# Feature tiles of the normed input on a step of 1,032 bytes instead of 1,024, beginning 32 bytes sooner

**Profile.** One profiled execution on the slowest core, in us unless ns is written; L12 is line 12 of the kernel. 1 busy time (PEld: TensorE's weight loads), 2 busy tenths in 40 slices (PEclk: granted clock), 3 DMA queues, 4 the chain that ended last, 5 costly groups with the idle time before them and its releaser, 6 DMA issues.

```text
span 1525.8 us, 22008 instructions
## 1 busy us (share of the span) xinstructions
PE 1449.4 (95%) x8752; PEld 1240.3 (81%) x8752; DVE 1117.4 (73%) x1816; ACT 774.8 (51%) x1071; POOL 70.5 (5%) x82
## 2 busy tenths in 40 slices
PE   5899979999999999999999999999999999999998
PEld 5888756899888889777899888856786678799987
DVE  6798867799777757666886566999986765566653
ACT  3765656445433645444655434556556545354442
POOL 0000000000000000000000001830011000000000
PEclk8999999999999999999999999999999999999999
DMA  9866533689677543336566555433334343345551
GB/s 386 330 232 261 221 131 122 230 343 367 244 304 301 188 157 139 138 117 241 180 248 241 175 214 193 149 119 113 136 128 176 111 165 111 110 166 194 194 193 55
DMA packets 42517, 298.56 MB, mean 196 GB/s; under 512 B 4656, under 2 KB 4912, under 8 KB 7472
## 3 DMA queue, kind: packets, MB, share of 16 engines
q1 hardware_dynamic: 39984, 283.52, 50.3%
q0 software_dynamic: 1568, 8.39, 1.5%
q10 hardware_dynamic: 864, 5.24, 1.0%
HBM read 292.94 MB, written 4.19 MB: 195 GB/s over the span
## 4 chain that ended last, share of the span: by engine, by line
PE 47%; DVE 20%; PEld 15%; issue 7%; ACT 6%; DMA 3%; PEldq 1%; POOL 0%; SPq 0%; DVEq 0%; ACTq 0%
PE ps L1063 20%; PE ps L1071 13%; PEld ps L1063 8%; PEld ps L1071 7%; DVE ring_at_lo L1391 6%; ACT w_hi L1377 3%; DMA ring_at<-stream 2%; PE ps L1126 2%; DVE ring_at L1240 2%; PE ps L2702 1%; DVE arena_at L2273 1%; PE ps L3384 1%; DMA mask_bits<-masks 1%; PE ps L1101 1%; DVE arena_at L3269 1%
## 5 line engine op out<-in xcount | busy, mean ns | idle before, releaser
L1391 DVE TENSOR_TENSOR ring_at_lo<-ring_at,w_hi 128x2048 fp32r<-128x2048 f32 x210 | 477.0, 2274 | 167.3 <-ACT w_hi L1377 166.8
L1377 ACT ACTIVATE w_hi<-ring_at 128x2048 fp32r<-128x2048 f32 x210 | 397.5, 1898 | 174.1 <-PE ps L1063 117.0
L1063 PE MATMUL ps<-w_hi,arena_at_lo 128*128 128x512 f32 x1104 | 301.5, 395 | 5.4 <-DVEq L4569 4.7
L1063 PEld LDWEIGHTS ps<-w_hi,arena_at_lo 128*128 128x128 f32 x1104 | 204.6, 188 | 47.8 <-DVEq L4569 5.1
L1071 PE MATMUL ps<-h_hi,w_hi 128*128 128x256 f32 x1344 | 220.4, 286 | 10.4 <-DVE ring_at_lo L1391 6.7
L1071 PE MATMUL ps<-hT_at_lo,w_hi 128*128 128x256 f32 x1344 | 211.4, 279 | 0.0
L1071 PE MATMUL ps<-h_hi,ring_at_lo 128*128 128x256 f32 x1344 | 211.3, 279 | 0.0
L1071 PEld LDWEIGHTS ps<-h_hi,w_hi 128*128 128x128 f32 x1344 | 183.5, 189 | 17.8 <-issue 9.9
L1071 PEld LDWEIGHTS ps<-h_hi,ring_at_lo 128*128 128x128 f32 x1344 | 181.0, 188 | 0.0
L1071 PEld LDWEIGHTS ps<-hT_at_lo,w_hi 128*128 128x128 f32 x1344 | 180.8, 188 | 0.0
L1063 PE MATMUL ps<-ring_at_lo,arena_at_lo 128*128 128x512 f32 x552 | 170.9, 391 | 0.0
(11 more groups left out here) (467 smaller groups left out, 1659.6 us busy)
## 6 DMA issues: line engine op xcount, KB each, us to landing
ring_at<-stream SPq DMA_DIRECT2D x266, 1024.0 KB, 4.9
arena_at_lo<-kept_hi POOLq DMA_DIRECT2D x4, 1024.0 KB, 7.1
arena_at<-bias ACTq DMA_DIRECT2D x4, 768.0 KB, 6.5
kept<-arena_at POOLq DMA_DIRECT2D x4, 512.0 KB, 4.8
arena_at<-kept ACTq DMA_DIRECT2D x2, 1024.0 KB, 5.8
x_res<-x SPq DMA_DIRECT2D x1, 1024.0 KB, 10.4
arena_at<-mem POOLq DMA_DIRECT2D x1, 1024.0 KB, 12.5
kept_hi<-arena_at_lo POOLq DMA_DIRECT2D x1, 1024.0 KB, 6.1
```

Of the source, the lines that this page charges most:

```text
L1063: mm = pe.matmul(k.ps[:, bank + t, :], x_tile(f, slice(t * P, (t + 1) * P)), w, start=first and n == 0, stop=last and n == 2)
L1377: act.activation(k.w_hi[:, r % HI, 0:n, :], k.ring[:, c % RING, 0:n, :], ACT.Identity).then_inc(k.hi_done, 1)
L1391: dve.tensor_tensor(k.w_lo[:, c % RING, 0:n, :], k.ring[:, c % RING, 0:n, :], k.w_hi[:, r % HI, 0:n, :].bitcast(F32), ALU.subtract).then_i ...
```

**Timings so far.**

| What | Value |
|---|---|
| median of the runs | 1531.26 us |
| span of the profiled execution | 1525.8 us |
| PE (matmul) busy | 1449.4 us, 95% |
| PEld (weight load) busy | 1240.3 us, 81% |
| DVE busy | 1117.4 us, 73% |
| ACT busy | 774.8 us, 51% |
| chain that ended last, L1063 | PE 20%, PEld 8% |
| chain that ended last, L1071 | PE 13%, PEld 7% |
| DMA | 298.56 MB, mean 196 GB/s |

**Task.**

```python
for layer in range(2):                                   # first block
    h = modulate(rmsnorm(x, norm_g[layer, 0]), sh1, sc1)
    x = x + g1 * rmsnorm(mixer(h), norm_g[layer, 1])     # mixer: h @ w_in, then SSD and attention, or mLSTM, then @ w_out
    h = modulate(rmsnorm(x, norm_g[layer, 2]), sh2, sc2)
    x = x + g2 * rmsnorm(square(relu(h @ mlp_w1[layer])) @ mlp_w2[layer], norm_g[layer, 3])
h = rmsnorm(x, norm_mix)                                 # second block
x = x + merged_branches(h @ w_in) @ w_out
x = x + cross_attention(rmsnorm(x, norm_x), rmsnorm(mem, norm_mem))
x = x + (silu(a) * b) @ w_down                           # a, b = split(rmsnorm(x, norm_ffn) @ w_gate_up)
```

**Change tried.**

`h_hi` leaves its own allocation and joins the block that is laid out by hand. It, `hT` and `h_lo` (which share one place) are now allocated with 258 floats for each feature tile, of which 256 are used. Both begin at 96 bytes past a multiple of 256; `hT` and `h_lo` began at 128 past it. So feature tile f begins 96 + 8f bytes past such a multiple instead of the same 128 for all f. The weight ring and the arena stay at 64 past a multiple of 256. No instruction is added or removed, and no wait changes.

```diff
         self.w_hi = sb("w_hi", [P, HI, CK, CN], F32R)
-        sb("high_gap", [P, 16])
-        self.h_hi = sb("h_hi", [P, KD, TOK], F32R)
         self.ones = sb("ones", [P, 2])
         self.fox_small = sb("fox_small", [P, 224])
 
         start = nc.sbuf_base
-        sizes = (("ring", 64, [P, RING, CK, CN]), ("hT", 128, [P, KD, TOK]), ("arena", 64, [P, ARENA]))
+        sizes = (("ring", 64, [P, RING, CK, CN]), ("hh", 96, [P, KD, TOK + 2]), ("hT", 96, [P, KD, TOK + 2]), ("arena", 64, [P, ARENA]))
         views, at = {}, start
         for name, phase, shape in sizes:
             at += (phase - at) % 256
...
         self.ring, self.w_lo = views["ring"], views["ring_lo"]
-        self.hT, self.h_lo = views["hT"], views["hT_lo"]
+        self.hT, self.h_lo, self.h_hi = (views[n][:, :, 0:TOK] for n in ("hT", "hT_lo", "hh_lo"))
         self.arena, self.arena_lo = Arena(views["arena"]), views["arena_lo"]
```

**Forecast.** TensorE was taken to bound the kernel where h is read, through the spacing of its matmuls. Savings of 2.6 us ("tok") and 4 us (streaming matmuls) made 6 to 7 us, so 1525 us, range 1511 to 1539 us.

**Effect.** The edit hardly moved the run time (+0.39%).

The changed kernel takes 1539.31 us (median of 8 runs, 1538.17 to 1541.25) beside 1532.3 us for the kernel before (8 runs, 1530.16 to 1536.89). The ratio of the times is 1.0039, with a 95% interval of 1.0027 to 1.0051: slower by about 6 us. The ratio and its interval are those on record; they are not exactly the ratio of the two medians. The profiled execution has a span of 1536.8 us against 1525.8 us. A run's time is about 1.8 us longer than its span, so the profiled execution of before would read about 1527.6 us, a little less than the fastest timed run of that kernel (1528.31 us, among the 31 used in the experiments): the two profiles lie further apart than the two kernels.

What follows compares the result with a forecast made beforehand.

Steps and rivals of the forecast that it cites:

- an address can move the spacing: TensorE matmuls with h: the offset between operand addresses plausibly costs 2 to 6 ns per matmul, in opposite directions by kind.
- the gain of 1 ns for each of the 4,032 streaming matmuls: Matmuls that stream h: eight phases average good and bad offsets, 4032 x 1 ns = 4 us saved.
- The 113 ns: 256-column matmuls streaming h: 0.1125 to 0.114 us in the product at 1371 us, against 0.1175 us at 331 us.
- The "tok" gain of 2.6 us: 512-column matmuls with h stationary: new tiles get back half of their 5 ns, 1056 x 2.5 ns = 2.6 us.
- The 5 ns by which arena tiles did better: 512-column matmuls: spacing 0.235 us with h stationary, 0.225 to 0.23 us with an arena tile nearer the weights' phase.
- The strongest other side: Streaming matmuls slow from 0.1175 to 0.12 us: 10 us less 3 us, about 1538 us; slower by over 0.2%: 30%.

**Why the prediction was wrong.**

**The main cause.** The change was forecast to save 6 to 7 us and cost about 6 us (1539.31 us beside 1532.3 us, ratio 1.0039). The cause is the step of 1,032 bytes, by which each feature tile begins 8 bytes further on in phase than the one before it. With this step and the start left where it was, the kernel took 1539.55 us, ratio 1.0052 (1.0036 to 1.0069). With the start moved by 32 bytes and the old step it took 1534.61 us, ratio 1.0016 (1.0000 to 1.0032). With old phase and step in the same new memory it took 1533.97 us, ratio 1.0006 (0.9989 to 1.0023). The time was lost on TensorE, in the spacing of the 256-column matmuls that stream a feature tile of h while weights are loaded. In the profiled executions gate_up, the last large product with h (1,056 such matmuls), took 123.6 us before and 128.9 us after. Before, all tiles began at one phase (128 bytes past a multiple of 256), and the matmuls could settle at 113.3 ns for nearly the whole product; after the change the spacing is 118.6 ns on average, with single ones of 114 to 125 ns. With the new layout for gate_up alone the kernel took 1536.06 us, ratio 1.0025 (1.0012 to 1.0039), so this one product costs about 3.8 us (by the interval, 1.8 to 6.0 us), but 2.1 us beside the kernel with the old layout in the same memory. If gate_up had always run at the long spacing of 117.8 ns before, the 0.8 ns lost on each of its 1,056 matmuls would be 0.9 us.

**How often the short spacing comes was not measured.** Each kernel has one profiled execution, and that of before was a fast one. The timed runs fit executions that differ in it: at one granted clock (0.991) nine runs of the kernel before took from 1529.13 to 1535.17 us, six of them up to 1530.62 us and three from 1533.08 us on. That these three had gate_up on the long spacing is a guess, since they left no trace.

**That an address can move the spacing was right.** No instruction and no programmed wait changed, and VectorE and ScalarE kept their busy times; the spacing of the matmuls changed.

**The step that failed is the gain of 1 ns for each of the 4,032 streaming matmuls, from averaging good and bad phases.** It was 4 us of the forecast sum of 6 to 7 us, and it had no row behind it: it took the mean over phases to be better than the old phase. The runs show the reverse. In gate_up and in up1 (768 matmuls, the first product of the second layer's MLP) the new tiles stand at 118.6 ns, 0.8 ns above the long level of the old phase (117.8 ns) and 5.3 ns above its short level (113.3 ns).

**The 113 ns were misread.** The forecast saw 0.1175 us at one place and 0.1125 to 0.114 us at another, took the second for a trait of gate_up, and did not ask why equal instructions at equal addresses have two spacings. The trace of before showed the answer: gate_up starts on the long spacing, waits 1.21 us for VectorE, and goes on with the short one until its end. In the PE timeline of the kernel before, around that wait (in brackets the idle time and what ended it), this is to be seen:

```profile
1346.39 0.63 PE L1071 MATMUL ps<-h_hi,w_hi 128*128 128x256 f32 x4
1346.86 0.63 PE L1071 MATMUL ps<-hT_at_lo,w_hi 128*128 128x256 f32 x4
1347.33 0.63 PE L1071 MATMUL ps<-h_hi,ring_at_lo 128*128 128x256 f32 x4
1349.18 0.71 PE L918 MATMUL ps<-con,arena_at 128*128 128x128 f32 x4 [1.21 <-DVE arena_at L951]
1349.64 0.70 PE L1071 MATMUL ps<-h_hi,w_hi 128*128 128x256 f32 x4
1350.18 0.62 PE L1071 MATMUL ps<-hT_at_lo,w_hi 128*128 128x256 f32 x4
1350.64 0.62 PE L1071 MATMUL ps<-h_hi,ring_at_lo 128*128 128x256 f32 x4
1351.09 0.62 PE L1071 MATMUL ps<-h_hi,w_hi 128*128 128x256 f32 x4
```

0.47 us for four before the wait, 0.45 us after it. In the execution of the kernel with the old phase and step in the new memory, up1 had 113.3 ns and gate_up 117.8 ns instead (the same 1.2 us wait left it long). The trace of before has the short spacing in another place too, on four tiles of up1, until TensorE waits 0.80 us for VectorE. At the same wait, after the same tiles, the kernel with the old layout in the new memory kept it. PE timeline around that wait, kernel before:

```profile
755.04 0.62 PE L1071 MATMUL ps<-h_hi,ring_at_lo 128*128 128x256 f32 x4
756.45 0.71 PE L1071 MATMUL ps<-h_hi,w_hi 128*128 128x256 f32 x4 [0.80 <-DVE ring_at_lo L1391]
757.00 0.63 PE L1071 MATMUL ps<-hT_at_lo,w_hi 128*128 128x256 f32 x4
757.47 0.63 PE L1071 MATMUL ps<-h_hi,ring_at_lo 128*128 128x256 f32 x4
```

Old phase and step in the new memory:

```profile
756.03 0.62 PE L1069 MATMUL ps<-hh_at_lo,ring_at_lo 128*128 128x256 f32 x4
757.44 0.70 PE L1069 MATMUL ps<-hh_at_lo,w_hi 128*128 128x256 f32 x4 [0.80 <-DVE ring_at_lo L1389]
757.97 0.62 PE L1069 MATMUL ps<-hT_at_lo,w_hi 128*128 128x256 f32 x4
758.43 0.62 PE L1069 MATMUL ps<-hh_at_lo,ring_at_lo 128*128 128x256 f32 x4
```

So in these two executions the level changes only at a break in the stream, and a break may also leave it as it was. What picks it was not found. In no trace of a step that changes the phase does it last: at a step of 1,040 bytes one tile of eight reaches 113 ns and the next one loses it; that kernel took 1536.54 us, ratio 1.0040 (1.0025 to 1.0055).

**Two effects, not one.** A bad phase costs even if all tiles share it: with all of them at 104 bytes past a multiple of 256 (8 bytes off a multiple of 16), on the old step, the spacing was 119.5 ns throughout and the kernel took 1539.82 us, ratio 1.0071 (1.0047 to 1.0094). Four of the eight tiles of the changed kernel begin off a multiple of 16 (118.7, 119.8, 118.4 and 119.9 ns in gate_up, against 117.2, 118.3, 118.1 and 118.8 ns for the other four). How the 6 us divide between these tiles and the change from tile to tile was not measured, but the step of 1,040 bytes has no such tile and lost as much. The Trainium skill, "SBUF — State Buffer", section "Door 1: The DMA port swizzle", gives SBUF lines of 16 bytes, and says that each access that crosses to a new line pays a penalty; a 1,024-byte row that begins 8 bytes into a line touches 65 lines instead of 64. By that rule the odd phase costs, and the 119.5 ns agree in direction. But tiles that all begin at the start of such a line (a step of 1,040 bytes) reach 119.6 and 120.3 ns as well, and arena tiles at 64 bytes past a multiple of 256 stood at 120.0 ns, so that rule does not order the spacings seen here.

**The other engines are not what sets the pattern.** After the change, up1 and gate_up both average 118.6 ns, tile by tile alike, with other work beside them on VectorE and ScalarE. The Trainium skill, "SBUF — State Buffer", section "SBUF: two separate sides", says that TensorE never waits on the other engines' ports; nothing in the traces speaks against it. That leaves TensorE's own two reads, of the streamed tile and of the weights, as the likeliest place. No run separates these two, so that they disturb each other is argued, not shown.

**The "tok" gain of 2.6 us did not come.** These 1,056 matmuls, with half a tile of h stationary and 512 weight columns streaming, were forecast to get 2.5 ns each. Where they follow one another without a break, their spacing went from 227.6 to 227.2 ns; at that rate all 1,056 give 0.4 us. The 5 ns by which arena tiles did better were put down to their phase; eight nearer phases gave back almost none of it.

**The strongest other side was close, in part by luck.** It had the streaming matmuls follow the arena's from 117.5 to 120 ns, 4032 x 2.5 ns = 10 us of loss, less 3 us of gain on "tok", 1538 us. It had the engine and the direction right, but neither size: the gain was an estimated 0.4 us, and the loss per matmul was 0.8 ns against the long level and 5.3 ns against the short one. Much of the 0.8 ns is hidden: up0 (the same product of the first layer) took 95.2 us instead of 95.0 us from first to last weight load, since its 768 matmuls also wait for other engines.

**What to carry to other kernels.**

Where equal instructions at equal addresses show two spacings in one trace, it is a state that a stream falls into, and a change of addresses can take the better one away; ask this before taking a mean over phases. Give the tiles that stream beside weight loads one phase and a step that keeps it, and measure which phase: 128 and 96 past a multiple of 256 were good ones here, 104 was not, and being a multiple of 16 is no guarantee. A padded step spreads the cost evenly here, and evenly was worse.

**What the runs showed of the hardware.**

- A 256-column fp32r matmul with a weight load beside it settles into repeating patterns. On the same tiles of h they depend on where the streamed tile begins: 113.3 or 117.8 ns at 128 past a multiple of 256, 116.4 or 117.6 ns at 96, 119.5 ns at 104. The one product that streams arena tiles, at 64 past it (48 matmuls), stood at 120.0 ns in all eight traces.
- At 128 + 40 bytes, after a tile at another phase (the kernel with the step alone), spacings of 123 or 124 and 136 or 137 ns alternate through most of the tile (126.6 ns on average).
- The Trainium skill, "TensorE: Matmul & The Clock Gate", section "Back-to-back issue gap", gives N/2.4 + 2.5 ns for an isolated matmul; for 256 columns that is an estimate of 109 ns. The shortest steady spacing here is 113 ns.
- All eight traces share a spell at half clock near 210 us. Others of 3.4 or 6.8 us are in some only: near 510 us in four of them, between 1285 and 1310 us in three. In the change's profile they account for up to 5.0 us of span (in1 1.7, xq 3.3), but over all runs for an estimated 0.8 us: a profiled pair of executions should be freed of them before its difference is read.
